# An RWKV recurrence on one core: a tile's chain over its two chunks is spread over the next tile's scores and inverse

## The chip, the cores and the metric

The kernel runs on one core of a Trainium2 chip. The metric is the time of the whole program on the device in microseconds (us), taken as the median of several runs. Engines are named as the profile names them: PE (TensorE; PEld is its weight load), DVE (VectorE), ACT (ScalarE), POOL (GpSimd), and SP, whose queue issues the loads from device memory.

## What is computed

The reference is two blocks over 1024 tokens of 1024 channels. The first is a gated recurrence with a linear attention branch; the second is an RWKV-7 layer and a layer of differential attention, each followed by an MLP. The change touches only the RWKV-7 recurrence (16 heads of 64 channels) and its group norm:

```python
def step(S, inp):
    r_t, w_t, k_t, v_t, a_t, b_t = inp
    sa = jnp.einsum('bhij,bhj->bhi', S, a_t)
    S = (S * w_t[:, :, None, :] + sa[..., None] * b_t[:, :, None, :]
         + v_t[..., None] * k_t[:, :, None, :])
    y_t = jnp.einsum('bhij,bhj->bhi', S, r_t)
    return S, y_t
...
y = _wkv7_scan(r, decay, k, v, -kk, kk * a)
y = _layer_norm(y, lnx_g, lnx_b, GN_EPS)               # per head
y = y + jnp.sum(r * k * r_k, axis=-1, keepdims=True) * v
y = y.reshape(bsz, t, c) * g
```

## The kernel before, in words

The program is a list of phases, one after the other; in each, every engine has its own stream of instructions, written out in the order in which it will run, with waits on semaphores between engines. The phase of the recurrence (class `Recurrence`) works on 8 tiles t of 128 tokens, each of two chunks c of 64 tokens. A tile has five stages, each a generator for each engine that gives way (`yield`) after every small piece:

- **elementwise(t)**: loads of w, k, a, r, v from scratch in device memory, then some 17 DVE operations on 128x1024, squares and exponentials on ACT, and three small products on PE: `norms` (L1982), `norms_back` (L1994), `bonus` (L2004). It fills the operands `ar`, `bk` and the decays `dec`.
- **scores(t)**: per chunk four quarter products (L2110), masked by DVE (L2141) into `m` and partly copied by ACT (L2159) into `l_c`; transposes `bt` (L2118, copied at L2166) and of v (L2126, copied at L2175).
- **inverse(t)**: the inverse of a 64x64 triangular matrix for each head, built in 6 levels for both chunks by turns. PE forms `p`, `z`, `zt` (all L2190), ACT copies `p` (L2265), DVE adds `z` and `zt` into f and g (L2243, L2244; the last level L2251), POOL masks the next level (L2275).
- **chain(t)**: for each chunk four links: right-hand side (L2311, L2314; ACT copies it, L2348), `u` (L2321, copy L2351), `update` of the state (L2331; eight DVE operations, L2370 and L2373), `y` (L2336, copy L2357). A chunk needs the state that the chunk before left, and its tile's inverse.
- **finish(t)**: the group norm of y on DVE (L2401 to L2419) with a square and a root on ACT (L2438, L2441), transposes on PE (L2391), scale and shift on ACT (L2450, four 128x128 each), and the sums and gate into the result (L2425, L2429).

`run` writes the order. It alternates two kinds of stretch. In one, inverse(t) is the main stream, and at each of its 17 `pump()` calls one piece of elementwise(t+1) and one of finish(t-1) are put in. In the other, the 8 links of chain(t) are the main stream and two pieces of scores(t+1) follow each link. All products of scores and inverse take PSUM banks from one ring of four (`main`); the updates, `norms`, `bonus` and the transposes of finish share a ring of two (`side`). PE, DVE and ACT run each their own list strictly in the order written. SP's queue is written in order too: `load(t + 1)`, five transfers, waits for the last readers of all five buffers in tile t, the transposes of v among them, and elementwise(t+1) on DVE starts by waiting for v, the last of the five (L2015).

## Time and profile before

| what | value |
| --- | --- |
| median of 3 runs | 4282.86 us (4280.08 to 4285.38) |
| the profiled execution's own time | 4281.51 us |
| its span in the trace | 4279.7 us |
| mean granted PE clock | 0.909 of full speed |
| the recurrence's products p of level 0, tile 0 to tile 7 | 1220.17 us to 1814.54 us from the span's start |

The span is the time from the first to the last instruction in the trace; what lies around it is 1.8 us. Busy shares of the whole span mix phases with different limits, so the recurrence is read by itself, between 1173 us and 1892 us.

### The profile page before, as it was taken

Reading aid. Unit: us, or ns where it says so; the run is one execution under the profiler, and the core shown is the slowest. Engines: PE = TensorE matmul, PEld = TensorE weight load, DVE = VectorE, ACT = ScalarE, POOL = GpSimd, SP = SyncE. Lnnn points to the kernel's source line nnn. Section 1 sums busy time; section 2 is a strip of 40 time slices with the busy share of each in tenths; the row PEclk is TensorE's granted clock in tenths of the full one; section 3 lists DMA queues with packets and bytes.
Section 4 is the critical chain, followed back from the end, with each engine's and each line's share of the span. In section 5 each row is a group of like instructions: output and inputs, shape, how many; then the busy total and the mean of one; then the engine's idle time right before and its main releaser. Section 6 shows DMA issues by size and latency. Waiting matters only on the chain.

```text
span 4279.7 us, 57350 instructions
## 1 busy us (share of the span) xinstructions
PE 3687.5 (86%) x24896; PEld 3070.0 (72%) x24896; DVE 1689.8 (39%) x2531; ACT 1471.7 (34%) x2364; POOL 1153.7 (27%) x647
## 2 busy tenths in 40 slices
PE   6984489999868788879899999989867698999997
PEld 5873477776658777867688888778666576888886
DVE  2015434553355666645311112520177653111125
ACT  3123434454423333333312212331277634122122
POOL 4210034343211221233322222332133333222222
PEclk9996589899979889989899999999788898999998
DMA  3110022344510100122111111222100222111112
GB/s 124 59 40 8 0 103 89 125 121 138 162 41 32 60 32 32 37 81 83 64 45 49 50 50 59 99 89 84 72 30 25 74 79 69 50 50 45 50 59 84
DMA packets 129290, 282.80 MB, mean 66 GB/s; under 512 B 10864, under 2 KB 60272, under 8 KB 128912
## 3 DMA queue, kind: packets, MB, share of 16 engines
q1 hardware_dynamic: 129040, 279.13, 19.5%
q8 instruction: 197, 3.23, 0.3%
q14 instruction: 53, 0.43, 0.0%
HBM read 232.43 MB, written 46.66 MB: 65 GB/s over the span
## 4 chain that ended last, share of the span: by engine, by line
PE 73%; DVE 15%; ACT 6%; issue 2%; DMA 2%; POOL 1%; SPq 0%; DVEq 0%; ACTq 0%
PE psum L480 55%; PE psum L2190 4%; DVE arena_float L3164 2%; DMA arena_float<-scratch_v 2%; PE psum L2110 1%; PE psum L2321 1%; PE psum L2314 1%; PE psum L2311 1%; PE psum L3018 1%; DVE tmp L2705 1%; PE psum L1982 1%; PE psum L3039 1%; ACT x_t L703 1%; PE psum L538 1%; DVE rena_float L523 1%
## 5 line engine op out<-in xcount | busy, mean ns | idle before, releaser
L480 PE MATMUL psum<-arena_float32r,arena_float32r 128*128 128x512 f32 x11328 | 2634.2, 395 | 108.7 <-POOL arena_float32r L419 46.0
L480 PEld LDWEIGHTS psum<-arena_float32r,arena_float32r 128*128 128x128 f32 x11328 | 2152.3, 191 | 582.0 <-POOL arena_float32r L419 49.9
L419 POOL TENSOR_TENSOR arena_float32r<-rena_float,arena_float32r 128x1024 fp32r<-128x1024 f32 x340 | 824.5, 2428 | 1675.0 <-ACT arena_float32r L412 1674.9
L412 ACT CAST arena_float32r<-rena_float 128x1024 fp32r<-128x1024 f32 x340 | 354.1, 1044 | 587.0 <-DMA rena_float<-in_w_down 297.0
L2705 DVE TENSOR_TENSOR tmp<-tmp 128x512 f32<-128x512 f32 x128 | 103.5, 839 | 508.4 <-ACT tmp L2692 508.4
L2190 PE MATMUL psum<-rena_float,rena_float 64*64 64x64 f32 x7168 | 254.3, 235 | 45.6 <-DVE rena_float L2244 32.9
L2190 PEld LDWEIGHTS psum<-rena_float,rena_float 64*64 64x64 f32 x7168 | 244.9, 150 | 59.7 <-issue 43.6
L2275 POOL TENSOR_TENSOR rena_float<-rena_float,const 128x512 f32<-128x512 f32 x96 | 137.3, 1438 | 539.2 <-PE psum L2190 280.8
L2692 ACT ACTIVATE tmp<-psum 128x512 f32<-128x512 f32 x128 | 71.2, 595 | 467.7 <-PE psum L480 467.7
L2753 DVE TENSOR_TENSOR x_t<-x_t,psum 128x1024 f32<-128x1024 f32 (+1 forms) x64 | 61.1, 954 | 382.8 <-PE psum L480 382.7
L1595 DVE SCALAR_TENSOR_TENSOR rena_float<-x_t,vec,rena_float 128x511 f32<-128x511 f32 (+1 forms) x96 | 98.4, 1039 | 92.5 <-ACT rena_float L1588 92.5
L3114 ACT ACTIVATE arena_float<-arena_float,small 128x256 f32<-128x256 f32 (+7 forms) x128 | 98.2, 768 | 70.2 <-DVE small L3169 69.5
L3039 PE MATMUL psum<-arena_float32r,arena_float32r 128*128 128x512 f32 (+3 forms) x384 | 99.2, 398 | 11.7 <-POOL arena_float32r L3233 10.3
L2265 ACT COPY rena_float<-psum 128x512 f32<-128x512 f32 x80 | 46.1, 587 | 179.7 <-PE psum L2190 179.3
L3164 DVE CUSTOM_DVE_ANT_0 arena_float<-psum,arena_float 128x256 f32<-128x256 f32 (+7 forms) x128 | 92.7, 755 | 14.9 <-PE psum L3039 11.2
L2697 ACT CAST arena_float32r<-tmp 128x512 fp32r<-128x512 f32 x128 | 78.5, 621 | 56.4 <-DVE tmp L2705 56.4
L3050 PE MATMUL psum<-const,arena_float 128*128 128x128 f32 x288 | 50.0, 308 | 53.8 <-ACT arena_float L3122 30.8
L1982 PE MATMUL psum<-const,arena_float 128*128 128x2 f32 x128 | 28.6, 354 | 76.7 <-ACT arena_float L2082 76.7
L3232 POOL TENSOR_TENSOR arena_float32r<-x_t,arena_float32r 64x256 fp32r<-64x256 f32 x64 | 47.5, 743 | 174.6 <-ACT arena_float32r L3101 172.1
L2709 DVE TENSOR_TENSOR arena_float32r<-tmp,arena_float32r 128x512 fp32r<-128x512 f32 x128 | 84.3, 690 | 26.0 <-ACT arena_float32r L2697 21.9
L3039 PEld LDWEIGHTS psum<-arena_float32r,arena_float32r 128*128 128x128 f32 x384 | 71.3, 219 | 22.1 <-issue 11.4
L3050 PEld LDWEIGHTS psum<-const,arena_float 128*128 128x128 f32 x288 | 36.6, 159 | 69.6 <-issue 25.3
(310 smaller groups left out, 3650.7 us busy)
## 6 DMA issues: line engine op xcount, KB each, us to landing
rena_float<-in_w_up SPq DMA_DIRECT2D x80, 512.0 KB, 3.3
rena_float<-in_w_down SPq DMA_DIRECT2D x80, 512.0 KB, 3.3
rena_float<-in_w_in SPq DMA_DIRECT2D x32, 512.0 KB, 3.4
rena_float<-in_w_kv SPq DMA_DIRECT2D x24, 512.0 KB, 3.3
x_t<-in_x_t SPq DMA_DIRECT2D x32, 256.0 KB, 6.1
rena_float<-in_w_out SPq DMA_DIRECT2D x16, 512.0 KB, 3.3
rena_float<-in_w_ple_gate SPq DMA_DIRECT2D x16, 512.0 KB, 3.3
rena_float<-in_w_r SPq DMA_DIRECT2D x16, 512.0 KB, 4.0
```

What stands on the lines that cost most here:

```text
L412: ac.do.copy(self.split(i)[0], self.whole(i)).then_inc(*self.high.mark(i))
L419: po.do.tensor_tensor(low, self.whole(i), high, ALU.subtract).then_inc(*self.low.mark(i))
L480: done = pe.do.matmul(out[:, half(h if self.h is None else n % 2)], part[:, kk, cols], x[:, kk, half(h)], start=first, stop=kk == self.kt ...
L1595: ve.do.scalar_tensor_tensor(out=dst[:, first:], in0=k.x_t[:, j, h * HALF + first - 1:last - 1], scalar=k.col("a_mu_2", self.MIX[m] * KT + ...
L2190: done = pe.do.matmul(bank[rows, j * C:(j + 1) * C], lhs_t[rows, j, :], rhs[rows, j, :], start=True, stop=True, skip_group_check=True)
L2275: po.do.tensor_tensor(tiles(self.q_c[c], C), tiles(self.l_c[c], C), repeat(k.cst("levels", C, at=i * C), KT), ALU.mult).then_inc(*self.inv ...
L2705: ve.do.tensor_tensor(k.tmp[:, half(h)], k.tmp[:, half(h)], k.tmp[:, half(h)], ALU.mult).then_inc(*mlp.on_vector.mark(("square", g, n, h)))
L2709: ve.do.tensor_tensor(mlp.hidden[1][:, n, half(h)], k.tmp[:, half(h)], mlp.hidden[0][:, n, half(h)], ALU.subtract).then_inc(*k.low_v.mark( ...
L3039: done = pe.do.matmul(unit[:, c0:min(c0 + HALF, n)], q[:, s, w, at], self.proj.k_parts[:, 2 * h + s, c0:min(c0 + HALF, n)], start=w == 1, ...
L3050: done = pe.do.transpose(unit[:, j * P:(j + 1) * P], row[:, j * P:(j + 1) * P], k.ident)
L3114: ac.do.activation(row, row, ACT.Exp, bias=st[:, 2 + s:3 + s], accum_out=st[:, 4 + s:5 + s]).then_inc(*self.on_scalar.mark(("exp", h, b, s)))
L3164: ve.do.tensor_tensor_reduce(out=rows[s][:, 0:n], in0=self.score.view((h, b, s))[:, 0:n], in1=bias[:, T - n:T], scale=1.0, scalar=-3e38, o ...
```

## The change

The loads of a tile are cut in two: w, k, a, r in `load`, and v in `load_v` with a semaphore of its own. `load(t)` no longer waits for the products that read v and is issued two tiles ahead in SP's list. DVE starts elementwise on w, k, a, r alone; only the last step of it waits for v. `run` is rewritten: in the stretch of scores(t+1), the scores are the main stream, the four links of chunk 0 of chain(t) follow its steps 0, 3, 6, 9, and a piece of finish(t-1) follows each even step. In the stretch of inverse(t+1), elementwise(t+2) goes in at each pump as before, and the four links of chunk 1 of chain(t) go in at the pumps 1, 4, 7, 9. DVE and ACT place the links one step later (`behind`). `m` gets a fourth buffer and `dec` a third, and the buffer `y_tok` moves to `k.tmp`. The number of operations stays the same but for ACT's table loads, which the order puts in: 79 in the program of the change against 69.

```diff
-            for name, dst in (("w", self.w_), ("k", self.k_), ("a", self.a_), ("r", self.r_), ("v", self.v_)):
+            for name, dst in (("w", self.w_), ("k", self.k_), ("a", self.a_), ("r", self.r_)):
                 sp.do.dma_start(dst, flat(name, t)).then_inc(*self.loaded.mark((name, t)))
+
+        def load_v(t):
+            if t:
+                sp.wait_ge(*self.side.done(("bonus", t - 1, 1)))
+                sp.wait_ge(*k.mm(("v_turned", "wkv", t - 1, 1)))
+            sp.do.dma_start(self.v_, flat("v", t)).then_inc(*self.v_loaded.mark(t))
...
         load(0)
+        load_v(0)
+        load(1)
+        load_v(1)
         for t in range(TT):
-            if t + 1 < TT:
-                load(t + 1)
             if t:
                 load_g(t - 1)
+            if t + 2 < TT:
+                load(t + 2)
+                load_v(t + 2)
...
-        ve.wait_ge(*self.loaded(("v", t)))
+        ve.wait_ge(*self.loaded(("r", t)))
...
-    def run(self, eng, elementwise, scores, inverse, chain, finish):
-        def pump_of(*streams):
-            def pump():
-                for s in streams:
-                    next(s, None)
-            return pump
-
+
+    FIRST, SECOND = (0, 3, 6, 9), (1, 4, 7, 9)
+
+    def run(self, eng, behind, elementwise, scores, inverse, chain, finish):
         def drain(*streams):
             for s in streams:
                 for _ in s:
                     pass
 
+        def beside_inverse(t, links):
+            nxt, step = elementwise(eng, t + 1) if t + 1 < TT else iter(()), itertools.count()
+
+            def pump():
+                next(nxt, None)
+                if next(step) - behind in self.SECOND:
+                    next(links, None)
+
+            inverse(eng, t, pump)
+            drain(nxt, links)
+
         drain(elementwise(eng, 0), scores(eng, 0))
-        for t in range(TT):
-            nxt = elementwise(eng, t + 1) if t + 1 < TT else iter(())
-            last = finish(eng, t - 1) if t else iter(())
-            inverse(eng, t, pump_of(nxt, last))
-            drain(nxt, last)
-            links, nxt = chain(eng, t), scores(eng, t + 1) if t + 1 < TT else iter(())
-            for _ in links:
-                next(nxt, None)
-                next(nxt, None)
-            drain(nxt)
-        drain(finish(eng, TT - 1))
+        beside_inverse(0, iter(()))
+        for t in range(TT - 1):
+            links, out = chain(eng, t), finish(eng, t - 1) if t else iter(())
+            for step, _ in enumerate(scores(eng, t + 1)):
+                if step % 2 == 0:
+                    next(out, None)
+                if step - behind in self.FIRST:
+                    next(links)
+            drain(out)
+            beside_inverse(t + 1, links)
+        out = finish(eng, TT - 2)
+        for _ in chain(eng, TT - 1):
+            next(out, None)
+        drain(out, finish(eng, TT - 1))
```

In the rows of order below, L2202 of the change is the product of L2190, L1993 is `norms`, L2323 and L2326 are the right-hand side, L2333 is `u`, L2005 is `norms_back`. The first place is PE at the start of inverse(t) of a middle tile; before:

```order
L2336 MATMUL psum<-arena_float_29696_1024_94,arena_float_22528_2048_104 64x64 x16
L2190 MATMUL psum<-const,arena_float_35840_512_109 64x64 x16
L2190 MATMUL psum<-const,arena_float_36352_512_110 64x64 x16
L2190 MATMUL psum<-arena_float_32768_1024_51,arena_float_35840_512_109 64x64 x16
L2190 MATMUL psum<-arena_float_33792_1024_52,arena_float_36352_512_110 64x64 x16
L1982 MATMUL psum<-const,arena_float_9216_1024_78 128x2 x8
```

The same place in the change, on to the first link `u` of chunk 1:

```order
L2202 MATMUL psum<-const,arena_float_37888_512_109 64x64 x16
L2202 MATMUL psum<-const,arena_float_38400_512_110 64x64 x16
L2323 MATMUL psum<-arena_float_32768_1024_51,arena_float_12288_2048_99 128x128 x8
L2326 MATMUL psum<-arena_float_31744_1024_87,arena_float_20480_2048_103 64x64 x16
L2202 MATMUL psum<-arena_float_34816_1024_53,arena_float_37888_512_109 64x64 x16
L2202 MATMUL psum<-arena_float_35840_1024_54,arena_float_38400_512_110 64x64 x16
L1993 MATMUL psum<-const,arena_float_9216_1024_78 128x2 x8
L2202 MATMUL psum<-arena_float_34816_1024_53,arena_float_36864_512_107 64x64 x16
L2202 MATMUL psum<-arena_float_36864_512_107,arena_float_34816_1024_53 64x64 x16
L2202 MATMUL psum<-arena_float_35840_1024_54,arena_float_37376_512_108 64x64 x16
L2202 MATMUL psum<-arena_float_37376_512_108,arena_float_35840_1024_54 64x64 x16
L2005 MATMUL psum<-const,stats 64x128 x16
```

The right-hand side of the old tile's chunk 1 now stands between level 0 and level 1, ahead of `norms`.

The second place is ACT in the stretch of the scores, from the copy of chunk 0's right-hand side to the transposes' copies (`L2351` is the copy of `u`); before:

```order
L2348 COPY arena_float_37888_1024_112<-psum 64x1024
L2159 COPY arena_float_31744_512_105<-psum 64x256 x2
L2351 COPY arena_float_28672_1024_93<-psum 64x1024
L2159 COPY arena_float_31744_512_105<-psum 64x256 x2
L2166 COPY arena_float_24576_1024_67<-psum 128x512 x2
```

In the change L2360 is the copy of the right-hand side, L2363 that of `u`, L2171 that of a quarter score, L2178 that of `bt`, and L2450 and L2453 are the square and the root of finish(t-1):

```order
L2171 COPY arena_float_33792_512_105<-psum 64x256 x2
L2360 COPY arena_float_39936_1024_112<-psum 64x1024
L2171 COPY arena_float_33792_512_105<-psum 64x256
L2450 ACTIVATE arena_float_11264_1024_80<-arena_float_10240_1024_79 128x1024
L2171 COPY arena_float_33792_512_105<-psum 64x256
L2178 COPY arena_float_26624_1024_69<-psum 128x512
L2453 ACT_TABLE_LOAD
L2453 ACTIVATE stats<-stats 128x16
L2363 COPY arena_float_30720_1024_86<-psum 64x1024
L2178 COPY arena_float_26624_1024_69<-psum 128x512
```

The copy of `u` now has a square, a table load and a root of the group norm ahead of it, and the copy of the right-hand side has two quarter copies ahead.

The third place is DVE between chunk 0's additions of level 2 and of level 3 in the inverse; before (L2243 and L2244 are those additions, the others elementwise but for L2425 and L2429 of finish):

```order
L2425 TENSOR_TENSOR arena_float_11264_1024_80<-arena_float_11264_1024_80,x_t 128x1024
L2243 TENSOR_TENSOR arena_float_33792_1024_52<-arena_float_33792_1024_52,psum 128x64x4
L2244 TENSOR_TENSOR arena_float_33792_1024_52<-arena_float_33792_1024_52,psum 128x64x4
L2046 TENSOR_TENSOR arena_float_12288_2048_99<-arena_float_0_1024_70,arena_float_7168_1024_98 128x16x64
L2049 COPY small<-arena_float_7168_1024_98 128x16
L2429 TENSOR_TENSOR x_t<-arena_float_11264_1024_80,arena_float_5120_1024_75 128x8x128
L2052 TENSOR_TENSOR arena_float_9216_1024_78<-arena_float_6144_1024_97,arena_float_2048_1024_72 128x1024
L2057 TENSOR_TENSOR arena_float_16384_2048_101<-arena_float_9216_1024_78,arena_float_8192_1024_77 128x16x64
L2243 TENSOR_TENSOR arena_float_32768_1024_51<-arena_float_32768_1024_51,psum 128x32x8
```

In the change the eight operations on the state (L2382, L2385) stand there, and those of finish are gone (L2255 is the addition of L2243):

```order
L2063 TENSOR_TENSOR arena_float_9216_1024_78<-arena_float_6144_1024_97,arena_float_2048_1024_72 128x1024
L2068 TENSOR_TENSOR arena_float_16384_2048_101<-arena_float_9216_1024_78,arena_float_8192_1024_77 128x16x64
L2382 TENSOR_TENSOR arena_float_32768_1024_51<-arena_float_32768_1024_51,psum 64x4x64
L2385 TENSOR_TENSOR arena_float_32768_1024_51<-arena_float_32768_1024_51,small 64x4x64
L2382 TENSOR_TENSOR arena_float_32768_1024_51<-arena_float_32768_1024_51,psum 64x4x64
L2385 TENSOR_TENSOR arena_float_32768_1024_51<-arena_float_32768_1024_51,small 64x4x64
L2382 TENSOR_TENSOR arena_float_32768_1024_51<-arena_float_32768_1024_51,psum 64x4x64
L2385 TENSOR_TENSOR arena_float_32768_1024_51<-arena_float_32768_1024_51,small 64x4x64
L2382 TENSOR_TENSOR arena_float_32768_1024_51<-arena_float_32768_1024_51,psum 64x4x64
L2385 TENSOR_TENSOR arena_float_32768_1024_51<-arena_float_32768_1024_51,small 64x4x64
L2255 TENSOR_TENSOR arena_float_34816_1024_53<-arena_float_34816_1024_53,psum 128x32x8
```

Two operations of finish, L2425 and L2429, have left this place, and the state's eight have come.

## Rows read from the trace of the kernel before

**Rows 1.** The page: busy time, share of the span and instructions.
```profile
PE 3687.5 (86%) x24896; PEld 3070.0 (72%) x24896; DVE 1689.8 (39%) x2531; ACT 1471.7 (34%) x2364; POOL 1153.7 (27%) x647
```

**Rows 2.** PE in order of time: start and us of level 0, tiles 0 and 7.
```profile
1220.17 2.08 PE L2190 MATMUL psum<-const,rena_float 64*64 64x64 f32 x64
...
1814.54 2.08 PE L2190 MATMUL psum<-const,rena_float 64*64 64x64 f32 x64
```

**Rows 3.** Windows of a tile: length, busy PE, PEld, DVE, ACT, POOL, PE clock, DMA.
```profile
1534.40:1562.30 27.90, 27.82 (x379) 26.03 (x376) 13.97 (x27) 12.19 (x21) 2.70 (x2) 1.00 0.03 7
1562.30:1620.20 57.90, 44.44 (x1033) 41.54 (x1031) 41.17 (x53) 17.56 (x29) 13.94 (x10) 0.82 0.14 54
1534.40:1620.20 85.80, 72.26 (x1409) 67.57 (x1407) 55.14 (x79) 29.75 (x49) 16.64 (x12) 0.88 0.11 39
```

**Rows 4.** PE in order of time in that tile's inverse, idle before in brackets.
```profile
1575.54 3.57 PE L1982 MATMUL psum<-const,arena_float 128*128 128x2 f32 x16 [7.44 <-ACT arena_float L2082]
1579.05 6.09 PE L2190 MATMUL psum<-rena_float,rena_float 64*64 64x64 f32 x128
...
1598.36 8.48 PE L2190 MATMUL psum<-rena_float,rena_float 64*64 64x64 f32 x192 [3.28 <-DVE rena_float L2244]
1607.78 1.15 PE L2190 MATMUL psum<-rena_float,rena_float 64*64 64x64 f32 x32 [0.94 <-DVE rena_float L2244]
```

**Rows 5.** DVE in order of time: elementwise's first operation, levels 2 and 3.
```profile
1570.99 2.29 DVE L2016 TENSOR_TENSOR_SCAN arena_float<-reset,arena_float 128x1024 f32<-128x1024 f32 x1 [4.14 <-DMA arena_float<-scratch_v]
...
1592.32 0.42 DVE L2243 TENSOR_TENSOR rena_float<-rena_float,psum 128x256 f32<-128x256 f32 x1 [1.08 <-PE psum L2190]
...
1603.95 0.41 DVE L2243 TENSOR_TENSOR rena_float<-rena_float,psum 128x256 f32<-128x256 f32 x1
```

**Rows 6.** Windows inside two inverses; columns as in rows 3.
```profile
1575.50:1579.10 3.60, 3.56 (x18) 3.54 (x18) 2.78 (x5) 3.56 (x5) 0.00 (x0) 0.50 0.00 0
1579.10:1585.00 5.90, 5.90 (x129) 5.89 (x128) 2.20 (x6) 4.26 (x6) 0.00 (x0) 0.60 0.01 3
1598.40:1606.90 8.50, 8.44 (x192) 8.30 (x192) 8.47 (x10) 0.61 (x2) 1.28 (x1) 0.65 0.02 4
1822.60:1831.00 8.40, 8.32 (x198) 7.95 (x199) 3.64 (x8) 4.03 (x9) 1.01 (x1) 0.80 0.01 4
```

**Rows 7.** PE in order of time: the last inverse undisturbed, and a link after it.
```profile
1831.34 19.55 PE L2190 MATMUL psum<-rena_float,rena_float 64*64 64x64 f32 x640
...
1855.97 2.07 PE L2321 MATMUL psum<-ena_float,ena_float 64*64 64x64 f32 x32 [1.09 <-ACT ena_float L2348]
```

**Rows 8.** PE in order of time: first link of a chunk, and its update.
```profile
1534.41 2.05 PE L2311 MATMUL psum<-rena_float,ena_float 128*128 128x128 f32 x16
...
1543.68 1.15 PE L2331 MATMUL psum<-rena_float,rena_float 128*64 128x64 f32 x32
```

**Rows 9.** ACT in order of time: square, table load and root, scale and shift.
```profile
1576.34 1.04 ACT L2438 ACTIVATE rena_float<-rena_float 128x1024 f32<-128x1024 f32 x1
...
1578.50 1.28 ACT L2087 ACT_TABLE_LOAD   x1
1579.79 0.18 ACT L2087 ACTIVATE stats<-psum 128x16 f32<-128x16 f32 x1
...
1587.70 1.50 ACT L2450 ACTIVATE rena_float<-psum,vec 128x128 f32<-128x128 f32 x4 [4.31 <-PE psum L2391]
```

**Rows 10.** Single lines over all tiles: ns min/median/max, first and last start.
```profile
L2370 DVE TENSOR_TENSOR rena_float<-rena_float,psum x64: 401/419/425, 1287.4 to 1875.8; 64x256 f32<-64x256 f32 x64
L2351 ACT COPY rena_float<-psum x16: 1005/1006/1012, 1285.1 to 1870.9; 64x1024 f32<-64x1024 f32 x16
L2159 ACT COPY rena_float<-psum x64: 363/365/369, 1213.5 to 1808.1; 64x256 f32<-64x256 f32 x64
L2166 ACT COPY rena_float<-psum x32: 570/585/592, 1215.7 to 1810.8; 128x512 f32<-128x512 f32 x32
```

**Rows 11.** PE in order of time in the first tile's inverse.
```profile
1235.83 3.58 PE L1982 MATMUL psum<-const,arena_float 128*128 128x2 f32 x16 [10.72 <-ACT arena_float L2082]
```

42 lines of the change are left out of this document (22 added, 20 removed).

## Prediction

> **What bounds the kernel now.** The page comes first: PE is busy for 86% of the span [rows 1], so the recurrence is worth no more than what PE loses in it. Next, PE in order of time: level 0 of the inverse starts at 1220.17 us in tile 0 and at 1814.54 in tile 7 [rows 2], so a tile takes 594.4 / 7 = 84.9 us. The windows of one middle tile (85.8 us long) say where they go [rows 3]. While chain and scores run, PE is busy for 27.82 of 27.9 us at full clock: nothing is lost there. In the inverse it is busy for 44.44 of 57.9 us, at a mean clock of 0.82. The whole loss lies in the inverse, in two forms.
>
> The first is waiting. PE's list shows 7.44 us ahead of `norms`, for ACT's square, and 3.28 and 0.94 us for DVE's additions [rows 4]. The first of these goes back to a load: DVE's scan, with which elementwise starts, waited last for the transfer of v [rows 5]. The reader is to see the order here: v's buffer is free only when the transposes that read it are through, which is the end of the scores, and the four other transfers stand behind the same wait.
>
> The second is the clock. After the 7.44 us `norms` runs at a granted clock of 0.50, the products behind it at 0.60, and those after the 3.28 us at 0.65 [rows 6]. 640 undisturbed small products take 19.55 us [rows 7], so 128 should take 3.9 and 192 should take 5.9; they took 6.09 and 8.48 [rows 4]. `norms` at half clock took 3.57; at full clock I take half, 1.8.
>
> So **PE's own work** in the tile is 72.26 busy [rows 3] less 1.8 + 2.2 + 2.6 of slow clock, which is 65.7 us. The other 20 of 85.8 us are to be had.
>
> **The load.** In the change w, k, a and r wait only for the last elementwise step that reads them, which lies in the inverse before. They land during the scores, and the 4.14 us that DVE waited and the 7.44 us on PE go. SP's list has v's load behind its own wait and g's load behind that; g is read a whole stretch later, v at the end of elementwise. I cost both at nothing: their cover is the inverse of over 40 us, against the few microseconds of a transfer.
>
> **The chain's second chunk** moves from the stretch where PE was full to the one where it waited. It is L2311 2.05 us, three links' pieces of 2.08 (L2314, L2321, L2336, all of the form and count of the 2.07 row), and the update 1.15 [rows 7, 8], some 9.1 us after the small overlaps. That alone shortens nothing but PE's waits: PE's work is the same. The right question is which waits the new order has. I went through the lists of PE, ACT and DVE for one middle tile, with the durations of the rows.
>
> *In the scores.* Four waits, where there was none.
> - The copy of the right-hand side (1.0 us, a copy like L2351) stands behind two quarter copies of 0.36, the second of which needs a mask of a quarter that PE makes only after the right-hand side. PE waits 0.8 us for it.
> - The update of chunk 0 needs ACT's copy of `u` and the copy of `bt` behind it. From the copy of the right-hand side on, ACT has 0.36 + 1.04 + 0.36 + 0.59 + 1.28 + 0.18 + 1.0 + 0.59 = 5.4 us of its own list [rows 9, 10], and some 1 us of hops for masks and sums of DVE. PE has `u`, two transposes and a quarter, 3.9 us. It waits 2.5 us.
> - The first transpose of finish needs the PSUM bank that the state's first half frees. DVE has a mask and three of eight operations of 0.42 [rows 10] after the update; PE has two quarters. It waits 1.2 us.
> - At the end ACT empties the banks that level 0 of the inverse takes: two quarters, twice 1.50 of scale and shift, two `bt`, the copy of y, 5.8 us. PE waits 1.3 us.
>
> *In the inverse.* The right-hand side of chunk 1 (4.0 us) stands ahead of `norms`. DVE reaches elementwise late, since L2425 of finish waits for the second 1.50 us of ACT and stands ahead of it. From there: the gate, f and g, scan, `kk0`, square. `norms` waits 1.1 us; level 1 then waits 1.1 for the copies of `p`, behind square, table load and exponential on ACT; 0.2 later. Between levels 2 and 3 DVE took 11.6 us before, 1592.32 to 1603.95 [rows 5], with the two operations of finish in it. Now it has instead eight on the state (8 x 0.45 us with their hops, 3.6 us for 3.5), 12.8 us in all by my list, and PE has 11.3 of work beside them: 1.5 us of waiting. Two more elementwise operations before chunk 1's addition give 2.3, and `bonus` 0.7. That is 4.5 us where the rows of before show 3.28, 0.94 and a little more [rows 4]: this place gains nothing but the clock.
>
> Sum of waits: 0.8 + 2.5 + 1.2 + 1.3 + 1.1 + 1.1 + 0.2 + 1.5 + 2.3 + 0.7 = 12.7 us. The largest is below the 3.28 us after which the clock fell to 0.65, and above the 1.09 us of [rows 7]; I put 0.6 us for a clock that falls now and then, as in the last inverse (0.80 over 8.4 us, [rows 6]). **A middle tile: 65.7 + 12.7 + 0.6 = 79 us** against 84.9.
>
> **The ends.** Tile 0's inverse has no chunk of a chain and loses 10.72 us ahead of `norms` [rows 11]; some 3 of it stay, since elementwise still has to reach the square, and 2 us of clock come back: -10. The scores after it carry half a chain and no finish: -7. The last inverse takes 9.1 us of chain and gives 1.3 of transposes and its own small waits away: +3. The last chain has finish(6) between its links on ACT: +3.
>
> **Sum**: 6 periods x -5.9 = -35.4; -17 for the first; +6 at the end: -46 us. Against the profiled execution, 4281.5 - 46 = 4235; the median shown is 1.4 above it, so **4236 us**, 1.1% faster.
>
> **Table loads.** The change has ten more. ACT's rows show one of 1.28 us with the next activation 0.01 us behind it [rows 9], and 1.28 is in the sums above. The Trainium skill (ScalarE: Activation LUTs, What ACT_TABLE_LOAD costs) puts a drain of some 1.38 us beside the 1.283 us, 2.66 in all. The trace agrees with the load and shows no drain. By the page the copy of `u` would come 1.38 us later in five tiles and the sum would be some 7 us higher.
>
> **Rivals.**
> 1. *ACT's list is the bound of the scores.* Four entries of ACT are waited for there, and each may be later than in my list. ACT's busy time in the stretch rises from 12.19 us [rows 3] to some 16 in 25, DVE's from 13.97 to 18, so both are full enough for it. With 3 to 5 us more a tile the gain is 16 to 28 us: 4255 to 4267. For it: in-order lists cross four times. Against: my terms take every hop already.
> 2. *The lists overlap better than.* DVE starts independent operations about 0.08 us before the last one's end (1592.32 to 1603.95 holds 12.5 us of operations in 11.6), which I took off nowhere. At 74 us a tile: 6 x 10.9 + 17 - 6 = 76, so 4207. The floor, no waiting at all, is 6 x 19.2 + 17 = 132, 4151.
> 3. *Slower.* If the wait for the copy of `u` is 3.3 us rather than 2.5, it reaches the length after which the clock fell to 0.65. The stretch of the scores, some 20 us of work at full clock before, would then run partly at 0.5 to 0.65. It decides where a tile loses more than 5.9 us by it, that is with some 10 us of work at 0.65, in every tile: 10 / 0.65 - 10 = 5.4. With all 20 us at 0.65 it is 10.8, so 4.9 x 6 = 29 us lost, less the 11 that the ends bring: 18 us slower, 4301. Against it: the chain's links with a wait of 1.09 us between them [rows 7] show no such loss, and no wait in my list reaches 3.28. The Trainium skill (TensorE: Matmul & The Clock Gate, What's actually happening) has the array throttled by default and released by activity. The trace agrees at the places of [rows 6].
> 4. *The load alone works.* PE's wait of 7.44 goes but the rest is lost in new waits of the scores: it is rival 1 at its end, or nothing.
>
> **How the numbers follow.** Forecast (a tile of 76.5 to 82, 4215 to 4255): 0.55. Rival 1 up to 4270: 0.17. Rival 2: 0.16. Within 0.2% (8.6 us, about what can be told from no change here): 0.06, which is rival 4 and the end of rival 1. Slower by more: 0.06. The range 4200 to 4264 holds the forecast, the nearer part of rival 2 and most of rival 1, 0.8 together. Faster 0.88, same 0.06, slower 0.06.
>
> **What would show it.** Right: `norms` (L1993) waits below 3 us; SP's loads of w start in the inverse, not at the end of the scores; windows of an inverse at a clock above 0.95; PE waiting ahead of L2343 for ACT L2363 by 2 to 3 us; the scores' stretch some 25 us and the inverse's 54. The step most likely to fail is the hand-made list of waits: a single wait above 4 us in either stretch, or a clock of 0.6 in the scores, would make the prediction wrong upward; waits that sum to under 8 us would make it wrong downward. DVE's rows between levels 2 and 3 should show 12 to 13 us.

## The result, and the profile after

The change makes the kernel 0.2% faster: a median of 4275.1 us (20 runs, 4269.9 to 4280.7) against 4283.1 (20 runs), ratio 0.998 (0.9973 to 0.9987). The forecast was 4236 us, in a range of 4200 to 4264. 8 us are gained and not 46, and the result lies outside the range. The profiled span is 4271.2 us, 8.5 less than before. PE's busy time has not fallen with it but risen, from 3687.5 [rows 1] to 3704.6 us, for the same 24896 instructions:

```profile
PE 3704.6 (87%) x24896; PEld 3079.2 (72%) x24896; DVE 1698.2 (40%) x2531; ACT 1487.9 (35%) x2374; POOL 1182.0 (28%) x647
```

Level 0 in PE's order, where [rows 2] stood for before, in tile 0 and in tile 7 (the two chunks are now apart, 32 products each):

```profile
1221.01 2.08 PE L2202 MATMUL psum<-const,rena_float 64*64 64x64 f32 x64
...
1799.24 1.15 PE L2202 MATMUL psum<-const,rena_float 64*64 64x64 f32 x32
```

With the starts of tile 1 (1305.27 before, 1291.93 after) and of the phase behind the recurrence (1900.23, 1893.05) they give a balance of the span:

| part | before | after | change | forecast |
| --- | --- | --- | --- | --- |
| up to level 0 of tile 0 | 1220.17 | 1221.01 | +0.8 | 0 |
| first period, tile 0 to 1 | 85.10 | 70.92 | -14.2 | -17 |
| six periods, tile 1 to 7 | 509.27 | 507.31 | -2.0 | -35.4 |
| tile 7 to the next phase | 85.69 | 93.81 | +8.1 | +6 |

The ends came nearly as forecast, 5 us short of it together. The other 33 us that are missing lie in the six middle periods: 84.55 us each in the mean, forecast 79. They are not alike. The first of them takes 80.35 us and the other five 85.3 to 85.5. The first starts behind a stretch of scores in which no finish runs, since there is no tile ahead of tile 0 to be finished. The window of that stretch, and PE at `norms` in the inverse behind it:

```profile
1270.32:1291.93 21.61, 19.06 (x236) 17.34 (x233) 11.05 (x20) 6.52 (x14) 1.94 (x2) 1.00 0.01 2
...
1300.65 1.95 PE L1993 MATMUL psum<-const,arena_float 128*128 128x2 f32 x16
1302.53 3.95 PE L2202 MATMUL psum<-rena_float,rena_float 64*64 64x64 f32 x128
```

The scores take 21.6 us at full clock, `norms` waits for nothing, and that inverse takes 52.2 us (1291.93 to 1344.12).

The windows of a later middle tile answer to [rows 3] and [rows 6] (columns as there). The first two are its scores and its inverse, the others places in them:

```profile
1515.00:1543.20 28.20, 24.44 (x245) 22.28 (x241) 16.16 (x26) 11.30 (x24) 2.55 (x2) 0.82 0.01 1
1543.20:1600.40 57.20, 50.19 (x1157) 46.12 (x1156) 38.53 (x52) 21.12 (x29) 19.59 (x10) 0.88 0.17 58
1530.30:1534.10 3.80, 2.72 (x21) 2.42 (x17) 1.99 (x5) 0.37 (x1) 0.00 (x0) 0.57 0.02 4
1537.10:1540.70 3.60, 3.60 (x34) 3.48 (x33) 0.69 (x1) 1.98 (x6) 1.27 (x1) 0.50 0.00 0
1556.90:1562.90 6.00, 5.95 (x128) 5.89 (x128) 1.09 (x4) 5.92 (x7) 0.00 (x0) 0.61 0.01 3
```

Before, this stretch of the scores took 27.90 us at clock 1.00 with a whole chain in it. Now it takes 28.2 with half a chain, at a mean clock of 0.82. PE's rows of the stretch show how the waits and the clock follow each other:

```profile
1523.50 2.08 PE L2333 MATMUL psum<-ena_float,ena_float 64*64 64x64 f32 x32 [1.10 <-ACT ena_float L2360]
1525.50 1.09 PE L2130 MATMUL psum<-const,ena_float 128*128 128x128 f32 x8
1526.53 1.16 PE L2122 MATMUL psum<-rena_float,ena_float 64*128 64x128 f32 x8
1529.26 1.15 PE L2343 MATMUL psum<-rena_float,rena_float 128*64 128x64 f32 x32 [1.58 <-ACT rena_float L2363]
1530.34 2.66 PE L2122 MATMUL psum<-rena_float,ena_float 64*128 64x128 f32 x16
1534.08 1.08 PE L2403 MATMUL psum<-const,rena_float 128*128 128x128 f32 x4 [1.08 <-DVE rena_float L2382]
1535.09 2.07 PE L2122 MATMUL psum<-rena_float,ena_float 64*128 64x128 f32 x8
1537.10 3.67 PE L2348 MATMUL psum<-rena_float,ena_float 128*64 128x64 f32 x32
...
1545.35 1.15 PE L2202 MATMUL psum<-const,rena_float 64*64 64x64 f32 x32 [1.00 <-ACT rena_float L2178]
```

The reader is to see four short waits, 1.10, 1.58, 1.08 and 1.00 us. From the second on, L2122's 16 records take 2.66 us (1.71 at full clock, in a row of experiment 6), L2348 3.67 (2.08 for the same product in this tile's inverse, at 1577.27).

PE in the same tile's inverse, where [rows 4] stood:

```profile
1553.97 2.90 PE L1993 MATMUL psum<-const,arena_float 128*128 128x2 f32 x16 [1.02 <-ACT arena_float L2094]
1556.95 6.03 PE L2202 MATMUL psum<-rena_float,rena_float 64*64 64x64 f32 x128
...
1584.19 1.15 PE L2202 MATMUL psum<-rena_float,rena_float 64*64 64x64 f32 x32 [2.83 <-DVE rena_float L2256]
1587.17 1.97 PE L2202 MATMUL psum<-rena_float,rena_float 64*64 64x64 f32 x32 [1.83 <-DVE rena_float L2256]
1589.07 3.57 PE L2015 MATMUL psum<-arena_float,const 128*128 128x512 f32 x4
```

The wait of 7.44 us ahead of `norms` is 1.02 now, and still `norms`, the 128 products, the 32 behind the last wait and `bonus` (L2015) run slow. ACT in the scores, with the group norm's table load and root ahead of the copy of `u` (L2363):

```profile
1526.20 0.59 ACT L2178 COPY rena_float<-psum 128x512 f32<-128x512 f32 x1 [0.97 <-PE psum L2130]
1526.80 1.28 ACT L2453 ACT_TABLE_LOAD   x1
1528.09 0.22 ACT L2453 ACTIVATE stats<-stats 128x16 f32<-128x16 f32 x1
1528.22 0.99 ACT L2363 COPY rena_float<-psum 64x1024 f32<-64x1024 f32 x1
```

DVE in the inverse: two elementwise operations, then the first additions of level 2 and of level 3 (the places of [rows 5]):

```profile
1550.60 2.23 DVE L2028 TENSOR_TENSOR arena_float<-arena_float,vec 128x1024 f32<-128x1024 f32 x1
1552.75 2.29 DVE L2031 TENSOR_TENSOR arena_float<-arena_float,arena_float 128x1024 f32<-128x1024 f32 x1
...
1570.49 0.42 DVE L2255 TENSOR_TENSOR rena_float<-rena_float,psum 128x256 f32<-128x256 f32 x1 [2.36 <-PE psum L2202]
...
1583.34 0.42 DVE L2255 TENSOR_TENSOR rena_float<-rena_float,psum 128x256 f32<-128x256 f32 x1
```

### The profile page after: what moved, and what is told of

It reads as the page before. It is cut to its first block, busy times and chain, and to the rows that moved or that the text cites. A ratio compares the mean times of both kernels' runs of the same rounds, so it can differ in the third digit from the quotient of the medians.

```text
span 4271.2 us, 57355 instructions
## 1 busy us (share of the span) xinstructions
PE 3704.6 (87%) x24896; PEld 3079.2 (72%) x24896; DVE 1698.2 (40%) x2531; ACT 1487.9 (35%) x2374; POOL 1182.0 (28%) x647
## 4 chain that ended last, share of the span: by engine, by line
PE 72%; DVE 16%; ACT 7%; issue 2%; DMA 1%; POOL 1%; SPq 0%; DVEq 0%; ACTq 0%
PE psum L481 55%; PE psum L2202 4%; DVE arena_float L3187 2%; PE psum L2122 1%; PE psum L2333 1%; PE psum L3041 1%; DVE tmp L2728 1%; PE psum L2348 1%; PE psum L2015 1%; ACT x_t L704 1%; PE psum L539 1%; DVE rena_float L524 1%; DVE x_t L667 1%; PE psum L3062 1%; PE psum L1107 1%
## 5 line engine op out<-in xcount | busy, mean ns | idle before, releaser
L2287 POOL TENSOR_TENSOR rena_float<-rena_float,const 128x512 f32<-128x512 f32 x96 | 165.7, 1741 | 496.4 <-ACT rena_float L2171 274.6
L2202 PE MATMUL psum<-rena_float,rena_float 64*64 64x64 f32 x7168 | 243.4, 228 | 34.8 <-DVE rena_float L2256 32.3
L2202 PEld LDWEIGHTS psum<-rena_float,rena_float 64*64 64x64 f32 x7168 | 233.6, 144 | 49.2 <-issue 42.9
L3073 PE MATMUL psum<-const,arena_float 128*128 128x128 f32 x288 | 49.9, 308 | 54.3 <-ACT arena_float L3145 32.1
```

Of the source, the lines that this page charges most:

```text
L2202: done = pe.do.matmul(bank[rows, j * C:(j + 1) * C], lhs_t[rows, j, :], rhs[rows, j, :], start=True, stop=True, skip_group_check=True)
L2287: po.do.tensor_tensor(tiles(self.q_c[c], C), tiles(self.l_c[c], C), repeat(k.cst("levels", C, at=i * C), KT), ALU.mult).then_inc(*self.inv ...
L3073: done = pe.do.transpose(unit[:, j * P:(j + 1) * P], row[:, j * P:(j + 1) * P], k.ident)
```

## The experiments

The theory after the result: the cut load gains, the new order on top gives it back, since its short waits stand where PE had none, and the clock falls there, on the path that bounds the tile. Rivals: the thin products of `norms` let the clock fall; the slow clock is covered and the lists themselves are the bound; the load gains nothing. Each kernel was timed in 4 to 8 runs beside the kernel before on the same chip (medians of 4281.5 to 4283.0 us for the kernel before). L2333 and the other line numbers are those of the change; kernels that add or drop lines have them shifted.

**1. The load alone.** The kernel before with the cut loads and the old order.

```diff
         load(0)
+        load_v(0)
+        load(1)
+        load_v(1)
         for t in range(TT):
-            if t + 1 < TT:
-                load(t + 1)
             if t:
                 load_g(t - 1)
+            if t + 2 < TT:
+                load(t + 2)
+                load_v(t + 2)
...
-        ve.wait_ge(*self.loaded(("v", t)))
+        ve.wait_ge(*self.loaded(("r", t)))
```

> The kernel before, with the cut loads alone (w, k, a, r early, v apart) and the old order of chain and finish. Theory C (what a tile costs is PE's work, its waits, and the slow clock after waits; the cut loads shorten the wait ahead of norms): from the rows of before, DVE could start the scan at 1566.8 instead of 1570.99, so norms starts some 4 us earlier, with a wait of 3.4 us instead of 7.44; 6 tiles x 4 and 6 to 7 us in tile 0 make 28 to 32 us, so about 4253. Clock after norms still 0.5 to 0.65. Rival W (the tile is bound by the lists of DVE and ACT further on, and PE's early start only turns into a later wait): within 8 us of before, 4275 to 4283.

Measured: 4264.1 us, ratio 0.9957 (0.9943 to 0.9971), 19 us gained where 28 to 32 had been expected. A part of the change is faster than the change. A tile takes 82.5 us (1517.12 to 1599.66). In PE's inverse some of the wait for the square has stayed, and the slow clock with it:

```profile
1555.71 3.57 PE L1992 MATMUL psum<-const,arena_float 128*128 128x2 f32 x16 [4.89 <-ACT arena_float L2093]
1559.21 5.71 PE L2201 MATMUL psum<-rena_float,rena_float 64*64 64x64 f32 x128
...
1578.15 8.28 PE L2201 MATMUL psum<-rena_float,rena_float 64*64 64x64 f32 x192 [3.29 <-DVE rena_float L2255]
```

**2. The order alone.** The change with the loads of before.

```diff
-            for name, dst in (("w", self.w_), ("k", self.k_), ("a", self.a_), ("r", self.r_)):
+            for name, dst in (("w", self.w_), ("k", self.k_), ("a", self.a_), ("r", self.r_), ("v", self.v_)):
...
+            if t + 1 < TT:
+                load(t + 1)
             if t:
                 load_g(t - 1)
-            if t + 2 < TT:
-                load(t + 2)
-                load_v(t + 2)
```

> The changed kernel with the old, tied loads: only the new order. v is read last at the end of the scores, so the five transfers start there and land some 8.5 us later; DVE's scan would start 3.4 us later than in the change. Theory C: 7 x 3.4 us or a little more, 4295 to 4305, slower than before: the new order alone loses 10 to 20 us. Rival: if the order is worth something by itself, this is at or below before, 4283 or less.

Measured: 4326.0 us, 1.0102 (1.0088 to 1.0116): slower than before by 43, and above the 4295 to 4305 expected. DVE's scan, ahead of `norms`, shows the old wait for v:

```profile
1581.95 2.43 DVE L2017 TENSOR_TENSOR_SCAN arena_float<-reset,arena_float 128x1024 f32<-128x1024 f32 x1 [5.37 <-DMA arena_float<-scratch_v]
```

So the load is worth 19 us in the old order and 51 in the new one (4326.0 to 4275.1), and the order by itself loses with either load (43 us, and 11).

**3. Wide norms.** The change, `norms` with 64 columns and not 2; the root on ACT reads one of each 32.

```diff
-            done = pe.do.matmul(bank[:, 2 * j:2 * j + 2], self.t_[:, j * P:(j + 1) * P], heads[:, ::HEAD], ...
+            done = pe.do.matmul(bank[:, j * C:(j + 1) * C], self.t_[:, j * P:(j + 1) * P], heads[:, ::2], ...
```

> The changed kernel; the sixteen products of norms have 64 columns each instead of 2 (the same sums, each written 32 times, the root reads one of each). PE's weight loads are the same. In the trace of the change norms takes 2.90 us at a clock of 0.64 after a wait of only 1.02 us, and the 128 products behind it 6.03 instead of 3.95. Theory N (it is the thin products of norms rather than the short wait that bring the clock down): the products behind run at 1.0 and take 4 us, 2 to 3 us a tile, 4256 to 4262. Theory C in its plain form (the wait brings it down): no change, 4272 to 4278, or slightly dearer by longer products.

Measured: 4271.9 us, 0.997 (0.9959 to 0.9982), 3 us below the change, which is less than the two intervals can tell apart. `norms` takes 2.00 us in every tile. The 128 products behind it, with a new wait of 0.98 for ACT between them, come out by turns: 5.50 us in three inverses (starting at 1393.91, 1561.04 and 1728.23) and 3.95, full speed, in the two between them with the same waits (1478.56 and 1645.69). So the clock falls here without thin products too, but not in every tile, and they may have a part in it. The trace shows one thing more. The inverse from 1464.82, with the products at full speed, takes 54.3 us, and the one from 1547.30 takes 56.5. Of the 2.2 us between them 1.55 are these products and 0.65 are `bonus` (3.42 for 2.77): slow clock in either place lengthens the tile.

**4. Idle products in two waits.** The change, with idle products into a bank that is overwritten, 4 ahead of chunk 0's wait for the right-hand side's copy and 6 ahead of the one for `u`'s copy.

```diff
+            if c == 0:
+                self.fill(pe, self.side.take(("update", t, c, 0)), ("update", t, c, 0), 4)
             pe.wait_ge(*self.chain_s(("rhs", t, c)))
...
+            if c == 0:
+                self.fill(pe, self.side.view(("update", t, c, 0)), ("update", t, c, 0), 6)
             pe.wait_ge(*self.chain_s(("u", t, c)))
```

> The changed kernel with idle work for PE: four products 128x128 of constants ahead of link u of chunk 0 and six ahead of its update, into the bank that the update overwrites; at 0.21 us each they fit in the waits of 1.10 and 1.58 us. Theory C (the stretch of the scores costs 28 us rather than 25 because the clock falls to 0.5 after these waits; it takes 4.2 us of PE time from 1530 to 1541): the clock stays at 1.0 in the scores, the stretch shortens by 2.5 to 4 us, 4250 to 4262. Rival W (the lists of ACT and DVE bind, the slow clock fills what would be a wait): no change beyond 4 us, or slower by the products that do not fit, 4275 to 4285.

Measured: 4272.1 us, 0.9975 (0.9965 to 0.9985). The clock stayed at 1.00 only until the wait that had no filling, 1.55 us ahead of the transpose L2403; behind it L2348 took 3.67 us again. The stretch took 27.6 us, and the clock had fallen later, not less. The time is above the 4250 to 4262 of the theory and below the 4275 of the rival. Next step: shorten that wait as well.

**5. Both waits filled, the third shortened.** As 4, and PE's pieces of finish one step later.

```diff
-                if step % 2 == 0:
+                if step % 2 == (behind == 0):
                     next(out, None)
```

> The changed kernel with the fills of e4 and PE's pieces of finish one step later, so that a quarter score fills the wait of 1.1 to 1.5 us ahead of the first transpose. Theory C: the e4 run kept the clock at 1.0 until that last wait, then it fell to 0.53; without the wait the scores stay at 1.0 and take some 25 us instead of 28.2, so 4250 to 4258. Rival: the stretch ends with ACT's list (the copies ahead of level 0), then 4268 to 4274.

Measured: 4255.3 us, 0.9938 (0.9925 to 0.995), 20 us faster than the change, and in the range expected. The wait ahead of the transpose went from 1.55 to 0.99 us. The window of the scores holds the same computation as the 28.2 us above, plus ten idle products:

```profile
1510.97:1535.28 24.31, 22.68 (x263) 20.60 (x261) 16.01 (x26) 10.36 (x21) 1.95 (x2) 1.00 0.01 2
```

Full clock, and 3.9 us shorter; the inverse is 57.6. The later order of finish was not run by itself, but 4 against 5 tells: PE's waits in the stretch sum to 1.55 us in 4 and to 1.53 in 5 (0.99 and 0.54), the inverses behind are 57.6 us in both, and yet the stretch is 3.3 us shorter with the clock at 1.00. This shows that the slow clock in the scores is on the path.

**6. The copy of `u` first.** The change, with one exchange in ACT's list in six tiles: `u`'s copy ahead of the table load and the root, with no idle products.

```diff
+                if behind and step == 4:
+                    next(links)
                 if step % 2 == 0:
                     next(out, None)
-                if step - behind in self.FIRST:
+                if step - behind in self.FIRST and step != 4:
                     next(links)
```

> The change, with one thing exchanged in ACT's list in six tiles: the copy of u stands ahead of the group norm's table load and root, not behind them. Theory (ACT's list makes the wait for the update, that wait of 1.6 us with the others brings the clock down in the scores): the wait of 1.58 us goes nearly to nothing, the later ones stay or grow a little, since the root and with it the group norm's transposes come 1 us later; 1 to 3 us a tile, 4256 to 4268. If moving the group norm's DVE and PE work out of the scores, and not ACT's list, is what made that other version fast, this one stays at 4272 to 4278.

Measured: 4257.8 us, 0.9942 (0.993 to 0.9955), 17 us faster than the change by an exchange of 2.5 us of ACT's work, and in the range expected.

```profile
1523.80 1.16 PE L2122 MATMUL psum<-rena_float,ena_float 64*128 64x128 f32 x8
1525.01 1.15 PE L2343 MATMUL psum<-rena_float,rena_float 128*64 128x64 f32 x32
1526.10 1.71 PE L2122 MATMUL psum<-rena_float,ena_float 64*128 64x128 f32 x16
1529.72 0.63 PE L2403 MATMUL psum<-const,rena_float 128*128 128x128 f32 x4 [1.92 <-DVE rena_float L2382]
1530.28 1.16 PE L2122 MATMUL psum<-rena_float,ena_float 64*128 64x128 f32 x8
1531.36 3.48 PE L2348 MATMUL psum<-rena_float,ena_float 128*64 128x64 f32 x32
```

The wait of 1.58 ahead of the update (L2343) is gone, and the two groups behind it are at full speed again (1.71 for 2.66, 1.16 for 2.07). Only L2348, behind the wait of 1.92, is slow. The stretch is 24.9 us; the inverse has stayed at 57.2.

**7. Idle products in the inverse.** Kernel 1 with idle products ahead of `norms` (14) and of products p of levels 1, 3 and 4, and kernel 5 with them ahead of `norms` (4) and of level 4 (12 and 7). Both have this edit, with their own numbers:

```diff
+        pe.wait_ge(*self.side.free(("norms", t)))
+        if t:
+            self.fill(pe, bank, 4)
         pe.wait_ge(*self.ea(("square", t)))
...
+        self.fill(pe, bank, fill)
+        for of in waits:
+            pe.wait_ge(*of)
...
+                self.product(pe, ("p", i, t, c), qv[c], self.fgv(c)[1], [self.inv_p((i, t, c)), self.g_ready(i - 1, t, c)],
+                             {(4, 0): 12, (4, 1): 7}.get((i, c), 0) if t + 1 < TT else 0)
```

> The kernel before with the cut loads (4264.1 in its own run), and idle products of constants on PE, 128x128, in its waits of the inverse: 14 ahead of norms, 14 ahead of the product p of level 3 chunk 1 (the wait of 3.29 us), 4 ahead of that of level 4 and 5 in level 1. Each goes into a bank that the next real product overwrites. Theory C: the clock no longer falls in the inverse (norms, the 128 and the 192 products behind: 3.3, 5.7 and 8.3 us at 0.62 to 0.67 would be 1.9, 3.9 and 5.9), 4 to 6 us a tile less where DVE is not the next bound, 4225 to 4245. Rival D (what PE loses to the slow clock in the inverse is hidden, since DVE's list is late by as much): the clock comes back but the time stays, 4258 to 4268.

> As e8, and idle products in the waits of the inverse too: 4 ahead of norms, 12 and 7 ahead of the two products p of level 4 (waits of 2.83 and 1.83 us). Theory C: the slow clock of 1.1 + 2.1 + 1.6 us in the inverse goes as well, 3 to 5 us a tile below e8, 4225 to 4240. Rival D: DVE's list is next, 0 to 2 us a tile below e8.

Measured: 4250.8 us for the first (kernel 1: 4264.1), between the theory's range and the rival's; 4256.6 for the second (kernel 5: 4255.3), no gain, as the rival has it at its upper end. In the first, the products behind the second filling run at full speed, 4.88 us for 160, and 13 us come back; the 128 behind `norms` still took 6.56. In the second the clock came back throughout (128 products 3.95, `bonus` 1.98), at the same time of 81.9 us a tile. PE's rows show that this is no proof that the clock is covered there:

```profile
1576.59 4.57 PE L2201 MATMUL psum<-const 128*128 128x128 f32 x24 [2.46 <-DVE rena_float L2263]
1581.09 1.15 PE L2211 MATMUL psum<-rena_float,rena_float 64*64 64x64 f32 x32
```

DVE's addition that was waited for ended at 1576.86, but the idle products lasted until 1581.1: they cost 4.2 us of the path and gave back about as much. Of what came back, 1.55 us can be read off: the addition ended 39.70 us behind the start of the inverse (1537.16), and 41.25 us behind it in kernel 5 (1576.53, from 1535.28), where the 128 products ahead of it took 5.49 us and not 3.95.

**8. The group norm beside the inverse.** The change, with only the mean and the centring of finish beside the scores and the rest at the inverse's pumps, from the third on.

```diff
+                if at >= 2:
+                    next(out, None)
...
-                if step % 2 == 0:
+                if step in (0, 2):
                     next(out, None)
...
-            drain(out)
-            beside_inverse(t + 1, links)
+            beside_inverse(t + 1, links, out)
```

> The changed kernel, but only the mean and the centring of finish(t-1) stay beside the scores; its root, table load, transposes, scale and gate go beside the next inverse, as before the change. Theory C: ACT's copy of u comes 1.5 us earlier, the waits ahead of update and of the first transpose go, the scores' stretch stays at full clock and takes some 23 to 24 instead of 28.2 us, but DVE gets 5 us of finish back beside the inverse, where it already holds PE up: the inverse 57.2 to 59 or 61; sum 4258 to 4275. Rival W: the two lists only trade places, 4272 to 4280.

Measured: 4235.8 us, 0.9898 (0.9882 to 0.9913), 39 us faster than the change and below everything expected (4258 to 4280). Two of its four runs took 4230 us and two 4242 to 4244, at mean clocks of 0.914 and 0.910; the trace is of the first kind. Windows of two tiles' scores and of an inverse:

```profile
1495.50:1521.30 25.80, 24.70 (x233) 23.00 (x232) 13.46 (x23) 7.69 (x15) 2.08 (x2) 0.74 0.01 1
1575.50:1597.10 21.60, 19.06 (x235) 17.34 (x234) 13.47 (x23) 7.58 (x15) 1.97 (x2) 1.00 0.01 2
1597.10:1652.60 55.50, 49.50 (x1165) 44.90 (x1165) 39.58 (x55) 22.28 (x35) 13.73 (x11) 0.91 0.17 59
```

ACT's busy time in the stretch has gone from 11.30 to 7.6 us; the waits for `u`'s copy and for the transposes are gone. The two tiles have the same list and the same wait of 1.10 us ahead of `u`, and one ran at a mean clock of 0.74, the other at 1.00, a difference of 4.2 us. Two of the seven stretches of scores in this trace are of the slow kind. In the inverse `norms` waits for nothing and runs at full speed (1.95 us, and 3.95 for the 128 products), as in the one tile of the change without finish in its scores. The slow clock that is left there is at the end, and it shows in the length: an inverse with `bonus` at 2.72 us takes 54.1 us (1521.35 to 1575.48), and one with it at 3.78, behind the same waits, 55.5.

```profile
1564.96 2.72 PE L2015 MATMUL psum<-arena_float,const 128*128 128x512 f32 x4
...
1640.87 3.78 PE L2015 MATMUL psum<-arena_float,const 128*128 128x512 f32 x4
```

**9. The same with the old loads.** Kernel 8 with the edit of 2.

> The same version (group norm beside the inverse, 4235.8 us) with the loads of before: all five tied to v's readers and issued one tile ahead. Theory that order and cut load each bring something of their own here: the load's wait ahead of norms is back (some 5 us on DVE, of which the chain's right-hand side hides 4 on PE), with its slow clock: 4275 to 4290. Rival, the order is what gains and the load was only needed by the crowded scores: 4240 to 4255.

Measured: 4306.2 us, 1.0052 (1.0039 to 1.0065), above the range expected. DVE's scan waits 6.34 us for v. The cut load is worth 70 us here.

**10. The same with the idle products of 4.** Kernel 8 with the edit of 4.

> The version with all but the mean and the centring of the group norm beside the inverse (4235.8 us), with 4 idle products ahead of chunk 0's wait for the copy of the right-hand side and 6 ahead of its wait for the copy of u. In that version one traced tile had its scores at full clock in 21.6 us and the one before had them partly slow (chunk products 2.76 us for about 2.1, transposes 3.08). If the clock still costs time in such tiles: 2 to 4 us in some tiles, 4222 to 4230. Rival: the waits of the scores are now too short to matter in most tiles, and the idle products lie on the path or in waits that end elsewhere: 4234 to 4240.

Measured: 4237.1 us, 0.9895 (0.988 to 0.991): nothing gained, the rival's range. All seven stretches of scores kept full clock but took 23.0 us and not 21.6: the six idle products, 1.60 us, stand where no wait is left. What this costs in every tile is about what the clock gives back in some.

**11. Gate behind the bonus.** Kernel 8, with DVE's sum and gate of finish (1.22 and 1.21 us) moved behind the product `bonus`.

```diff
-                if at >= 2:
+                if 2 <= at < 6 or at > 11:
                     next(out, None)
```

> The version with the group norm beside the inverse (4235.8 us), with two of its DVE operations on 128x1024, the sum with the bonus and the gate (1.22 and 1.21 us), moved from ahead of the state's eight operations to behind the product bonus, where DVE waited 1.1 to 2.7 us for PE. The sum of DVE's work stays. Theory (in the inverse DVE's list up to the bonus is the bound): PE's wait of 3.48 us ahead of level 4's first product falls by some 2.4, the inverse is that much shorter: 6 tiles x 2.4 = 14 us, 4220 to 4226, and up to 4214 if the clock stays up behind the shorter wait. Rival (the wait only moves to the additions of the next level, since DVE is full throughout): 4233 to 4238.

Measured: 4219.1 us, 0.9851 (0.9835 to 0.9868), 17 us faster than kernel 8, in the range expected and the fastest here. PE's waits for the additions in kernel 8, and then in this one:

```profile
1549.56 3.02 PE L2202 MATMUL psum<-rena_float,rena_float 64*64 64x64 f32 x96 [0.99 <-DVE rena_float L2256]
...
1560.08 1.98 PE L2202 MATMUL psum<-rena_float,rena_float 64*64 64x64 f32 x32 [3.48 <-DVE rena_float L2256]
1563.06 1.97 PE L2202 MATMUL psum<-rena_float,rena_float 64*64 64x64 f32 x32 [1.00 <-DVE rena_float L2256]
```

```profile
1559.18 1.15 PE L2202 MATMUL psum<-rena_float,rena_float 64*64 64x64 f32 x32 [2.84 <-DVE rena_float L2256]
1562.16 1.97 PE L2202 MATMUL psum<-rena_float,rena_float 64*64 64x64 f32 x32 [1.83 <-DVE rena_float L2256]
```

The wait of 0.99 us and 0.64 of the 3.48 are gone, and with them 0.8 of slow clock (1.15 for 1.98); the third wait grew by 0.83. An inverse takes 53.4 us, 0.7 to 2.2 less than kernel 8's, and two tiles in a row 75.0 and 75.2. The place was as expected, the way not quite: less came off the long wait than the 2.4 us expected, and the rest off the one before it and the clock. That the order of DVE's list up to the bonus lengthens the inverse is shown by this. It does not account for all of the 17 us: six inverses shorter by 0.7 to 2.2 us make 4 to 13, and the rest goes with the clock in the scores, which was slow in one stretch of seven here and in two of seven in kernel 8's trace.

## Why the prediction was wrong

By its own steps, for a middle tile:

| step | forecast | measured |
| --- | --- | --- |
| copy of the right-hand side | 0.8 | 1.10 |
| update behind the copy of `u` | 2.5 | 1.58 |
| first transpose of finish | 1.2 | 1.08 |
| banks for level 0 | 1.3 | 1.00 |
| `norms` | 1.1 | 1.02 |
| level 1, for copies of p | 1.1 and 0.2 | 0 and 0.23 |
| additions of level 3, two chunks | 1.5 and 2.3 | 2.83 and 1.83 |
| `bonus` | 0.7 | 0 |
| sum of waits | 12.7 | 10.7 |
| slow clock | 0.6 | 9.5 |
| PE's own work | 65.7 | 65.1 (the rest) |
| tile | 79.0 | 85.3 |

The list of waits was named in the prediction as the step most likely to fail, and it held in the main: eight of its ten waits came, the first of level 1 and that of `bonus` did not, and the sum is 2 us too high. (The 0.23 us of level 1 was for POOL's mask, not for ACT's copy of p; level 3's first wait was nearly twice its forecast.) The failed step is "I put 0.6 us for a clock that falls now and then"; the runs showed 9.5 us a tile in its place. That figure is the sum of what the rows of after take over what the same groups take at full clock: in the scores 0.95 (L2122 x16), 0.9 (x8), 1.6 (L2348) and 0.45 (L2403), 3.9 together, which is just what experiment 5 took off the stretch; in the inverse 1.1 (`norms`, 2.90 for 1.8), 2.1 (128 products, 6.03 for 3.95), 0.8 (32 products, 1.97 for 1.15) and 1.6 (`bonus`, 3.57 for 1.98), 5.6. Before, it was 6.6 (the prediction's 1.8 + 2.2 + 2.6), all in the inverse. Against the forecast the clock brings 8.9 us, and the waits give 2.0 back and PE's own work 0.6.

The mechanism was rival 3's, with one clause of it wrong: that the clock needs a wait of about 3.3 us to fall. I had taken the bound from two rows, 3.28 us with a fall behind it and 1.09 without, and counted every wait of my list as harmless because each was below 3.28. The trace of before already spoke against it. The last inverse, from which I took the 0.6 us, had no wait of 3.28 us ahead of its slow stretch but one of 2.30 (after 0.62 and 0.75), and 128 products took 5.50 us behind it, 1.6 us more than at full clock:

```profile
1822.59 5.50 PE L2190 MATMUL psum<-rena_float,rena_float 64*64 64x64 f32 x128 [2.30 <-ACT rena_float L2265]
```

Two waits of my list, 2.5 and 2.3 us, were of that size. The runs showed falls behind 1.58 (the change), 1.55 (experiment 4), 1.92 (6), 1.02 (`norms`) and even 1.10 us (one tile of 8). A wait by itself does not decide it: 1.10 us let the clock fall in one tile of kernel 8 and not in the next, and a wait of 1.90 us in kernel 5 (1538.33) had full speed behind it. The Trainium skill (TensorE: Matmul & The Clock Gate, What's actually happening) has the clock throttled by default, released by activity and set by how busy PE has been of late. The traces agree in so far as no single wait tells the tiles with a fall from those without; the prediction cited the page and then went on with a bound by the longest single wait.

What was right: w now loads in the inverse before (issued at 1501.06 us, 14 us ahead of the stretch of scores at 1515, where before it was issued at the end of that stretch); the cut load's 4.14 us on DVE are gone; DVE's rows between the additions of levels 2 and 3 are 12.85 us apart (1570.49 to 1583.34), forecast 12.8; ten more table loads, one of them in the rows above with 1.28 us and the next activation 0.01 us behind it (1526.80 to 1528.09). The Trainium skill (ScalarE: Activation LUTs, What ACT_TABLE_LOAD costs) adds a drain of some 1.38 us to the load; the trace shows none, as in the prediction's rows, and the measurement decides. What did not come of the other signs: the inverse's clock is 0.88 and not above 0.95, and its length 57.2 us and not 54.

"This place gains nothing but the clock", on the inverse, was half right: the place gained nothing, and neither did the clock. The two stretches are 28.2 and 57.2 us; before they were 27.9 and 57.9. Moving 9.1 us of chain out of the scores made room for waits and a slow clock of the same size. Experiments 5 and 6 give 20 and 17 us back by acting on the waits and the clock of the scores alone, that is 3 us a tile. It is also shown where the rest lay: the group norm had gone into a stretch whose ACT list PE waits on (8: 39 us), and two of DVE's operations stood ahead of the bonus (11: 17 us, part of it clock). The change's own trace says the same of the group norm: the one tile without it in the scores took 21.6 and 52.2 us, the next ones 28.2 and 57.2.

How much of the 5.6 us of slow clock in the change's own inverse lengthens it, and how much other lists cover, can be told in part. In kernel 5 `norms` at full speed was followed by a wait of 1.03 for ACT, so its 1.1 us were covered. The 2.1 us of the 128 products were not: experiments 3 and 7 show inverses shorter, or an addition earlier, by what these products gave back. Nor was that of `bonus` in kernel 8, and in the change PE runs from the last wait (1.83 us) through `bonus` into the next scores without another, up to the 1.10 us ahead of `u` that stand in every tile.

Left open: why the same wait of 1.10 us let the clock fall in one tile and not in the next, and why the 128 products of experiment 3 were slow and fast by turns. No kernel here changes PE's activity ahead of such a place and nothing else.

## What to carry to other kernels

A wait that is put where PE had none can cost more than its length: price it also as 1 to 4 us of slow work behind it, even at 1 to 2 us a wait, and look in the trace of before for the shortest wait with slow products behind it, not for the longest. When work moves beside another stream, compare it with what that stream's in-order engines already carry; here the links of a chain needed ACT's copies at once, and a root with its table load ahead of one of them was worth 17 us. And try a change's parts singly: here one part brought 19 us by itself, the other lost 43, and the second became a gain only once the group norm was elsewhere and the first was in place (8 against 1: 28 us).

## What the runs showed of the hardware

- TensorE's granted clock went down to 0.50, the level of 1.2 GHz, in a stretch whose waits were 1.0 to 1.6 us each (1537.10 to 1540.70 us of the change's trace), and stayed at 1.00, 2.4 GHz, through a stretch with waits of 1.10 and 1.35 us (the second of kernel 8's, 1575.50 to 1597.10). I had not expected the first.
- DVE and POOL slow each other. Two elementwise operations on 128x1024 took 2.23 and 2.29 us while POOL's masks ran (1.20 and 1.22 before, at 1573.20 and 1575.45 us, with POOL idle), and the four masks took 9.34 us (2.3 each, where one alone takes 1.27):

```profile
1539.18 1.27 POOL L2287 TENSOR_TENSOR rena_float<-rena_float,const 128x512 f32<-128x512 f32 x1 [12.61 <-ACT rena_float L2171]
1546.83 9.34 POOL L2287 TENSOR_TENSOR rena_float<-rena_float,const 128x512 f32<-128x512 f32 x4 [6.37 <-DVE rena_float L2240]
```

What put them side by side is DVE's own list. POOL's four masks waited 6.37 us for DVE's operation L2240, and that one came at 1546.00, right behind the sum and the gate of finish (1543.60 to 1546.09); elementwise followed at 1548.40. Where finish does not stand there, in the change's first middle tile and in kernel 8, POOL's masks end before the first of the two operations starts (1296.08 and 1298.15 us; 1601.23 and 1603.30 in kernel 8), and the two take 1.19 and 1.21 us. The first of them stands ahead of the square that `norms` waits for, so about 1 us of that wait should be of this; no run changes it alone. The Trainium skill (GPSIMD Engine Reference, Specifications) has POOL share its SBUF interfaces with DVE, with contention where a DVE instruction has two SBUF inputs, as these have; the traces agree.
